# Gated recurrence: two chunks' outputs as one product over all rows with zeros between them, scores by four chunks with equal sub-blocks together

## The chip, the cores and the metric

The kernel runs on one core of a Trainium2 chip. The metric is the device time of one execution in microseconds (us). TensorE (PE in the profile; its weight loads are shown apart as PEld) multiplies, VectorE (DVE), ScalarE (ACT) and GpSimd (POOL) work on elements, SyncE (SP) issues most transfers. PE writes its results to PSUM, eight banks of 512 f32 columns by 128 rows, from where ACT and DVE fetch them.

## The reference

One step of a two-layer streaming encoder: layer 0 is a gated linear recurrence (HGRN2), layer 1 a sparse attention, each followed by a convolutional feed-forward net. The step has 1024 new frames of one stream (the prompt) and 16 frames of each of eight running streams. The change touches the recurrence of layer 0 alone, eight heads with keys and values of 128. Cut to what matters (the reference walks in blocks of 32 frames; any block length gives the same result):

```python
def step(S, xs):                       # one block of frames, per head
    qb, kb, vb, gb = xs
    G = jnp.cumsum(gb, axis=2)
    diff = G[:, :, :, None, :] - G[:, :, None, :, :]
    decay = jnp.exp(jnp.where(tri[:, :, None], diff, -jnp.inf))
    A = jnp.einsum('bhtk,bhsk,bhtsk->bhts', qb, kb, decay)          # scores
    o = jnp.einsum('bhts,bhsv->bhtv', A, vb) \
        + jnp.einsum('bhtk,bhkv->bhtv', qb * jnp.exp(G), S)         # outputs
    G_last = G[:, :, -1:, :]
    S_new = jnp.exp(G_last[:, :, 0, :])[..., None] * S + jnp.einsum(
        'bhsk,bhsv->bhkv', kb * jnp.exp(G_last - G), vb)            # state
    return S_new, o
```

The outputs are normed, gated, and projected with an output matrix.

## The kernel before

The frames lie along the columns: 1024 of the prompt as 16 chunks of 64 (`NC`, `CH`), then 128 of the running streams. The function `hgrn_phase` runs a loop over h from 0 to 9, written out, and each round (a pass here) does three things on PE, interleaved: the four projections of head h from the normed input (f, values, q, gate; `W.block`, `values_part`), the recurrence of head h − 1, and the output projection of head h − 2 (`out_unit`, 24 units of 128 output rows by 384 columns). So passes 1 to 7 have projections and a recurrence, passes 2 to 8 a recurrence and output units, and pass 8 has no projections.

There is no scheduler: each engine runs its own `body(h)` in the order of the code, and semaphores (`hold`) tie the engines together. On PE a pass runs as follows.

- L739 turns the decayed keys `k_end`; ACT copies the result to `k_endT` (L499).
- The scores (`attend`, L742 to L748). A chunk's 64 × 64 score block is made in four sub-blocks of 16 query columns, because the keys are scaled to the middle of the sub-block (`k_mid`). Sub-block i_ has 16 (i_ + 1) keys: a product of 128 contraction rows, 16, 32, 48 or 64 weight columns and 16 moving columns. The result lies with the keys along the rows of the bank `rb[3]`: an even chunk in rows 0 to 63, an odd one in rows 64 to 127, at the same columns. Chunk by chunk all four sub-blocks are made; after each two chunks two output units follow (L763 to L769). A unit is three products (L292 to L294: high by high, high by low, low by high) and writes one of three banks `lin[0]` to `lin[2]`; unit n waits until DVE has added unit n − 3 to `x` (`add_out`, L602 to L606).
- L771 makes the scores of the running streams and reports `att_done`; DVE then masks the scores into `attT` (L598: even chunks' rows, then odd ones', then L600 for the streams) while PE makes the last eight units.
- L780 and L784 make the states' increments; DVE chains the 16 states (L636, L639), while PE projects f of head h (72 products).
- L798, then the outputs (L814 to L822): for each chunk a product of the values with its masked scores (L818: 64 contraction rows, the upper or lower half, by 64 columns) and, but for chunk 0, one of the state before it with the decayed queries (L820: 128 rows by 64 columns) on top. Even chunks go to bank `rb[1]`, odd ones to `rb[2]`. After each four chunks one part of the next values' projection follows (`values_part`, 12 products). L824 and L827 make the streams' outputs and report `o_done`.
- Two more value parts; then L836 sums the squares of the outputs, which ACT has made from the banks (L520), L843 turns the values, and the projections of q and gate follow, 72 products each.

DVE meanwhile makes the next head's decay in a row after L798: new stream states (L649), a reciprocal (L656), a scan (L663), then the exponents of `k_mid` (L673, after `o_done`, since `states` lies in the same memory) up to `k_end` (L681); ACT takes their exponential (L531). At the end of a pass DVE makes the gate (L716), then spreads the streams' values (L611), and only then adds the first unit.

An f32 product runs in two passes and leaves two records on PE and two on PEld; the projections' halves (`hi`, `lo`, type fp32r) and the turns leave one. The line numbers in all rows are those of the code below.

Of the kernel before, what the change touches and what calls it, by code (L numbers as in the profile page):

```python
# [27 lines left out]
P = 128  # L28
# [3 lines left out]
T_PROMPT = 1024  # L32
# [5 lines left out]
PT = NT - 1  # L38
# [29 lines left out]
class Space:  # L68
# [5 lines left out]
    def take(self, name, shape, dtype=F32, at=None):  # L74
        size = int(np.prod(shape[1:])) * (2 if dtype == BF16 else 4)
        size = (size + 31) // 32 * 32
        if at is None:
            at = self.at
            self.at += size
            assert self.at <= self.end, (name, self.at - self.end)  # L80
        t = self.nc.alloc_sbuf_tensor_at(name, list(shape), dtype, offset=at)
        t_at[name] = at
        return t
# [228 lines left out]
def hgrn_phase(nc, env, x):  # L312
# [8 lines left out]
    tmp1, tmp2 = take("hg_tmp1", [P, T]), take("hg_tmp2", [P, T])  # L321
    q_dec = take("hg_q_dec", [P, T])
    q_mid = take("hg_q_mid", [P, T])
    k_end = take("hg_k_end", [P, T])
    k_endT = take("hg_k_endT", [P, NT, P])
    turn_rows = k_endT[:, :, :].rearrange("p t c -> p (t c)")
    vals = take("hg_v", [P, NT, P])
    gate = take("hg_gate", [P, T])
    attT = take("hg_attT", [P, PT * CH])
    attTs = take("hg_attTs", [P, P])  # L330
    k_mid = take("hg_k_mid", [P, NC * SB * NS * (NS + 1) // 2])
    states = take("hg_states", [P, NC, P], at=t_at["hg_k_mid"])
# [18 lines left out]
    with ExitStack() as ctx:  # L351
# [18 lines left out]
        later = Ahead(nc, env, "ff0", env["ffn_first"][0], t_at["hg_raw"], acc_at=env["ff_y_hi"], sq_at=env["ff_a_ext"],  # L370
                      slots=12, direct=4)
        ADDED = (HEADS - 1) * KB * G
        block = ctx.enter_context(nc.Block())

        def k_at(i):
            return NC * SB * i * (i + 1) // 2
# [6 lines left out]

        def o_parts(buf):

            chunks = buf[:, 0:T_PROMPT].rearrange("p (c two t) -> p c two t", two=2, t=CH)
            banks = [(chunks[:, :, n], rb[1 + n][:, :].rearrange("p (c t) -> p c t", t=CH)) for n in range(2)]
            return banks + [(buf[:, T_PROMPT:T], rb[3][:, 0:T_SAMPLE])]

        def units_before(h):  # L390
# [176 lines left out]
        def _(dve):  # L567
# [19 lines left out]
            def body(h, par0):  # L587
                r = h - 1

                def mask_scores(half_):  # L590
                    if half_ == 0:
                        hold(dve, att_done, r + 1, tk)
                    if half_ < 2:
                        for i in range(NS):
                            rows = slice(half_ * CH, half_ * CH + SB * (i + 1))
                            dst = attT[rows, :].rearrange("p (c t) -> p c t", t=CH)[:, :, i * SB:(i + 1) * SB]
                            src = rb[3][rows, :].rearrange("p (c t) -> p c t", t=CH)[:, :, i * SB:(i + 1) * SB]
                            dve.tensor_tensor(dst, src, spread(tri[rows, i * SB:(i + 1) * SB].unsqueeze(1), dst.shape), ALU.mult)  # L598
                    else:
                        dve.tensor_tensor(attTs[:, :], rb[4][:, 0:P], own[:, :], ALU.mult).then_inc(att_masked, 1)  # L600
# [121 lines left out]
        def _(pe):  # L722
# [6 lines left out]
            def body(h, par0):  # L729
# [9 lines left out]
                        i = pe.transpose(rb[t // 4][:, t % 4 * P:(t % 4 + 1) * P], k_end[:, t * P:(t + 1) * P], ident[:, :])  # L739
                    i.then_inc(turned, 1)  # L740

                def attend(c):  # L742
                    rows, col = c % 2 * CH, c // 2 * CH
                    for i_ in range(NS):
                        n = SB * (i_ + 1)
                        at = k_at(i_) + c * n
                        pe.matmul(rb[3][rows:rows + n, col + i_ * SB:col + (i_ + 1) * SB], k_mid[:, at:at + n],
                                  q_mid[:, c * CH + i_ * SB:c * CH + (i_ + 1) * SB], start=True, stop=True)  # L748

                def out_unit(n):  # L750
                    nb, g = divmod(n, G)
                    if n == 0:
                        hold(pe, n_dve, (h - 2) * 2 + 2, tk)
                        hold(pe, W.lo_done, slab_base(h) + 1, tk)
                    if n < G and has(h, 2, 9):
                        hold(pe, act_evac, h * 12 - 2 + n, tk)
                    else:
                        hold(pe, dve_evac, (h - 2) * 24 + n - 2, tk)
                    W.product(pe, lin[g][:, 0:GT], par0, nb * P, o_hi[:, g * GT:(g + 1) * GT],
                              o_lo[:, g * GT:(g + 1) * GT], True, True).then_inc(W.units, 1)  # L760

                out_here = has_out and has(h, 2, 10)
                for c in range(0, NC, 2):  # L763
                    if has(h, 1, 9):
                        attend(c)
                        attend(c + 1)
                    if out_here:
                        out_unit(c)
                        out_unit(c + 1)  # L769
                if has(h, 1, 9):  # L770
                    pe.matmul(rb[4][:, 0:P], k_mids[:, :], q_mid[:, T_PROMPT:T], start=True, stop=True).then_inc(att_done, 1)  # L771
                if out_here:
# [38 lines left out]
                    if late:  # L811
                        i.then_inc(W.units, 1)

                for c in range(NC):  # L814
                    if has(h, 1, 9):
                        rows = slice(c % 2 * CH, (c % 2 + 1) * CH)
                        out = rb[1 + c % 2][:, c // 2 * CH:(c // 2 + 1) * CH]
                        pe.matmul(out, vals[rows, c // 2, :], attT[rows, c // 2 * CH:(c // 2 + 1) * CH], start=True, stop=c == 0)  # L818
                        if c:
                            pe.matmul(out, states[:, c - 1, :], q_dec[:, c * CH:(c + 1) * CH], start=False, stop=True)  # L820
                    if has(h, 0, 8) and c % 4 == 3:
                        values_part(c // 4)  # L822
                if has(h, 1, 9):
                    pe.matmul(rb[3][:, 0:P], vals[:, NT - 1, :], attTs[:, :], start=True, stop=False)  # L824
                    hold(pe, s_in, (r + 1) * 16, tk)
# [2038 lines left out]
```

## Time and profile before

| | |
|---|---|
| median of 3 runs | 3704.69 us (3702.85 to 3707.26) |
| span of the profiled execution | 3705.3 us |
| TensorE with work | 3475.8 us, 94% of the span |
| weight loads | 3081.9 us, 83% |
| VectorE with work | 2123.1 us, 57% |
| ScalarE with work | 1170.8 us, 32% |

The span runs from the first to the last instruction. It lies between the times of the runs, so nothing of size lies around it. The shares are means over ten phases; the recurrence is the first, up to about 865 us. Matmuls are pipelined, and a record of PE begins when the product is taken up and ends when its last column is out: a record can last 0.3 us while the next begins after 0.17. So the time that a product costs is read from start to start, not from the records' lengths. The granted clock is given in shares of 2.4 GHz: 1.00 is 2.4 GHz, 0.50 is 1.2 GHz, and what lies between is a mean over a stretch.

### The profile page before, as it was taken

How to read it: one execution, taken by the hardware profiler on the slowest of the kernel's cores; microseconds unless marked ns; L12 is line 12 of the kernel's file. 1: busy time of each engine (PE TensorE's matmuls, PEld its weight loads, DVE VectorE, ACT ScalarE, POOL GpSimd, SP SyncE). 2: the span in 40 equal slices, each digit the busy share in tenths (PEclk: the TensorE clock that was granted, in tenths of full speed). 3: DMA queues.
4: the chain of work that ended last, by engine and by line, in shares of the span. 5: the costliest groups of instructions: out<-in, count | busy, mean ns of one | idle time of the engine just before them, and what ended most of it. 6: DMA issues, size and time to landing. Idle time of an engine off the chain costs nothing. (4 is left out here: it accounts for less than half of the span.)

```text
span 3705.3 us, 50524 instructions
## 1 busy us (share of the span) xinstructions
PE 3475.8 (94%) x19780; PEld 3081.9 (83%) x19780; DVE 2123.1 (57%) x3935; ACT 1170.8 (32%) x1961; POOL 238.5 (6%) x349
## 2 busy tenths in 40 slices
PE   5999999998999999999788977899989999999997
PEld 4898899987999999999762973454579999999996
DVE  5466665565545555556688666763334545555556
ACT  4233333334111111113236757673433111111112
POOL 3000000001000000002000011000001000000001
PEclk8899999998999999999858987899999999999998
DMA  2111111110111111112002220004421111111111
GB/s 92 35 41 36 41 41 36 37 40 26 40 40 46 46 40 41 40 40 106 21 1 91 78 73 19 12 32 159 171 103 43 40 40 45 41 46 41 41 40 65
DMA packets 57360, 191.70 MB, mean 52 GB/s; under 512 B 7017, under 2 KB 23409, under 8 KB 52529
## 3 DMA queue, kind: packets, MB, share of 16 engines
q1 hardware_dynamic: 52992, 167.89, 13.7%
q0 software_dynamic: 4144, 20.71, 1.5%
q8 instruction: 156, 2.56, 0.3%
q14 instruction: 68, 0.55, 0.1%
HBM read 166.64 MB, written 21.93 MB: 51 GB/s over the span
## 5 line engine op out<-in xcount | busy, mean ns | idle before, releaser
L292 PE MATMUL ff1lin<-ff1h_hi,ff1w_hi 128*128 128x384 f32 x1056 | 354.7, 336 | 7.3 <-DVE ff1w_lo L286 6.0
L292 PE MATMUL ff0lin<-ff0h_hi,ff0w_hi 128*128 128x384 f32 x1056 | 353.8, 335 | 4.4 <-DVE ff0w_lo L286 4.4
L294 PE MATMUL ff1lin<-ff1h_hi,ff1w_lo 128*128 128x384 f32 x1056 | 353.9, 335 | 0.0
L293 PE MATMUL ff1lin<-ff1h_lo,ff1w_hi 128*128 128x384 f32 x1056 | 353.9, 335 | 0.0
L293 PE MATMUL ff0lin<-ff0h_lo,ff0w_hi 128*128 128x384 f32 x1056 | 353.3, 335 | 0.0
L294 PE MATMUL ff0lin<-ff0h_hi,ff0w_lo 128*128 128x384 f32 x1056 | 353.2, 334 | 0.0
L292 PE MATMUL hg_lin<-hg_h_hi,hg_w_hi 128*128 128x384 f32 x768 | 271.4, 353 | 15.8 <-POOL hg_h_lo L165 14.4
L293 PE MATMUL hg_lin<-hg_h_lo,hg_w_hi 128*128 128x384 f32 x768 | 264.0, 344 | 0.0
L294 PE MATMUL hg_lin<-hg_h_hi,hg_w_lo 128*128 128x384 f32 x768 | 263.8, 344 | 0.0
L292 PEld LDWEIGHTS ff1lin<-ff1h_hi,ff1w_hi 128*128 128x128 f32 x1056 | 199.1, 189 | 9.3 <-DVE ff1w_lo L286 6.6
L292 PEld LDWEIGHTS ff0lin<-ff0h_hi,ff0w_hi 128*128 128x128 f32 x1056 | 198.7, 188 | 4.8 <-DVE ff0w_lo L286 4.7
L1138 DVE TENSOR_TENSOR x<-x,ff1lin 128x384 f32<-128x384 f32 x264 | 141.8, 553 | 102.8 <-PE ff1lin L294 101.8
L1138 DVE TENSOR_TENSOR x<-x,ff0lin 128x384 f32<-128x384 f32 x264 | 141.8, 552 | 102.5 <-PE ff0lin L294 101.6
L293 PEld LDWEIGHTS ff1lin<-ff1h_lo,ff1w_hi 128*128 128x128 f32 x1056 | 199.1, 189 | 0.1
L294 PEld LDWEIGHTS ff1lin<-ff1h_hi,ff1w_lo 128*128 128x128 f32 x1056 | 199.1, 188 | 0.0
L293 PEld LDWEIGHTS ff0lin<-ff0h_lo,ff0w_hi 128*128 128x128 f32 x1056 | 198.6, 188 | 0.1
L294 PEld LDWEIGHTS ff0lin<-ff0h_hi,ff0w_lo 128*128 128x128 f32 x1056 | 198.6, 188 | 0.0
L292 PE MATMUL ff1lin<-ff1y_hi,ff1w_hi 128*128 128x384 f32 x528 | 180.0, 341 | 2.5 <-DVE ff1w_lo L286 2.5
L292 PE MATMUL ff0lin<-ff0y_hi,ff0w_hi 128*128 128x384 f32 x528 | 179.9, 341 | 2.5 <-DVE ff0w_lo L286 2.5
L293 PE MATMUL ff1lin<-ff1y_lo,ff1w_hi 128*128 128x384 f32 x528 | 179.9, 341 | 0.0
L294 PE MATMUL ff1lin<-ff1y_hi,ff1w_lo 128*128 128x384 f32 x528 | 179.8, 340 | 0.0
L293 PE MATMUL ff0lin<-ff0y_lo,ff0w_hi 128*128 128x384 f32 x528 | 179.8, 340 | 0.0
(429 smaller groups left out, 7685.7 us busy)
## 6 DMA issues: line engine op xcount, KB each, us to landing
ff_raw<-in_weights SPq DMA_DIRECT2D x132, 512.0 KB, 3.5
hg_raw<-in_weights SPq DMA_DIRECT2D x40, 512.0 KB, 3.5
as_keys<-in_cache_k SPq DMA_DIRECT2D x16, 1024.0 KB, 4.9
as_vals<-in_cache_v SPq DMA_DIRECT2D x8, 2048.0 KB, 10.1
se_keys<-in_cache_ki SPq DMA_DIRECT2D x8, 1024.0 KB, 4.9
pb_raw<-in_weights SPq DMA_DIRECT2D x12, 512.0 KB, 3.5
x<-in_x SPq DMA_DIRECT2D x3, 1536.0 KB, 8.5
x_keep<-x POOLq DMA_DIRECT2D x1, 4608.0 KB, 18.3
```

Source lines behind the costliest of these rows:

```text
L292: pe.matmul(out, w_hi, x_hi, start=start, stop=False)
L293: pe.matmul(out, w_hi, x_lo, start=False, stop=False)
L294: return pe.matmul(out, w_lo, x_hi, start=False, stop=stop)
L1138: dve.tensor_tensor(xs, xs, lin[n % 6][:, 0:GT], ALU.add).then_inc(down_out, 1)
```

## The change

Three edits. The masked scores `attT` get 1024 columns in place of 512: a chunk's 64 columns have a place of their own, in rows 0 to 63 for an even chunk and 64 to 127 for an odd one, and the other half of the rows stays at the zeros that a memset put there once. So the values of two chunks (128 rows) and their scores make one product of 128 columns, on top of which the two states' products come as before; the output of chunk c now lies in bank 1 + c // 8, in the chunks' order. Second, the scores are made for four chunks at a time, sub-block 0 of all four, sub-block 1 of all four, then 2, then 3, and four output units follow. Third, `k_end` moves to the place of `tmp1` in SBUF. No semaphore is added or removed.

```diff
-    k_end = take("hg_k_end", [P, T])
+    k_end = take("hg_k_end", [P, T], at=t_at["hg_tmp1"])
...
-    attT = take("hg_attT", [P, PT * CH])
+    attT = take("hg_attT", [P, T_PROMPT])
...
+        WEAVE = 4
...
-            chunks = buf[:, 0:T_PROMPT].rearrange("p (c two t) -> p c two t", two=2, t=CH)
-            banks = [(chunks[:, :, n], rb[1 + n][:, :].rearrange("p (c t) -> p c t", t=CH)) for n in range(2)]
+            banks = [(buf[:, n * BANK:(n + 1) * BANK], rb[1 + n][:, :]) for n in range(2)]
...
-                            dst = attT[rows, :].rearrange("p (c t) -> p c t", t=CH)[:, :, i * SB:(i + 1) * SB]
+                            dst = attT[rows, :].rearrange("p (c two t) -> p c two t", two=2, t=CH)[:, :, half_, i * SB:(i + 1) * SB]
...
-                def attend(c):
+                def attend(c, i_):
                     rows, col = c % 2 * CH, c // 2 * CH
-                    for i_ in range(NS):
-                        n = SB * (i_ + 1)
-                        at = k_at(i_) + c * n
-                        pe.matmul(rb[3][rows:rows + n, col + i_ * SB:col + (i_ + 1) * SB], k_mid[:, at:at + n],
-                                  q_mid[:, c * CH + i_ * SB:c * CH + (i_ + 1) * SB], start=True, stop=True)
+                    n = SB * (i_ + 1)
+                    at = k_at(i_) + c * n
+                    pe.matmul(rb[3][rows:rows + n, col + i_ * SB:col + (i_ + 1) * SB], k_mid[:, at:at + n],
+                              q_mid[:, c * CH + i_ * SB:c * CH + (i_ + 1) * SB], start=True, stop=True)
...
-                for c in range(0, NC, 2):
+                for c0 in range(0, NC, WEAVE):
                     if has(h, 1, 9):
-                        attend(c)
-                        attend(c + 1)
+                        for subs in ((0, 1), (2, 3)):
+                            for i_ in subs:
+                                for c in range(c0, c0 + WEAVE):
+                                    attend(c, i_)
                     if out_here:
-                        out_unit(c)
-                        out_unit(c + 1)
+                        for n in range(c0, c0 + WEAVE):
+                            out_unit(n)
...
-                for c in range(NC):
+                def pair_out(k):
+
+                    out = rb[1 + k // 4][:, k % 4 * P:(k % 4 + 1) * P]
+                    pe.matmul(out, vals[:, k, :], attT[:, k * P:(k + 1) * P], start=True, stop=False)
+                    for c in (2 * k, 2 * k + 1):
+                        if c:
+                            pe.matmul(out[:, c % 2 * CH:(c % 2 + 1) * CH], states[:, c - 1, :], q_dec[:, c * CH:(c + 1) * CH],
+                                      start=False, stop=c % 2 == 1)
+
+                for k in range(PT):
                     if has(h, 1, 9):
-                        rows = slice(c % 2 * CH, (c % 2 + 1) * CH)
-                        out = rb[1 + c % 2][:, c // 2 * CH:(c // 2 + 1) * CH]
-                        pe.matmul(out, vals[rows, c // 2, :], attT[rows, c // 2 * CH:(c // 2 + 1) * CH], start=True, stop=c == 0)
-                        if c:
-                            pe.matmul(out, states[:, c - 1, :], q_dec[:, c * CH:(c + 1) * CH], start=False, stop=True)
-                    if has(h, 0, 8) and c % 4 == 3:
-                        values_part(c // 4)
+                        pair_out(k)
+                    if has(h, 0, 8) and k % 2 == 1:
+                        values_part(k // 2)
```

The first place is the score stretch on PE at the start of a pass, after the turns of `k_end` (L739). The rows are instructions in their order (one row for a product, whatever its records), with the size of the result: 48x16 is sub-block 2. Before:

```order
L739 MATMUL hg_rec<-c_ident,hg_k_end 128x128 x9
L747 MATMUL hg_rec<-hg_q_mid,hg_k_mid 16x16
L747 MATMUL hg_rec<-hg_q_mid,hg_k_mid 32x16
L747 MATMUL hg_rec<-hg_q_mid,hg_k_mid 48x16
L747 MATMUL hg_rec<-hg_q_mid,hg_k_mid 64x16
```

The same four follow for the second chunk, and then two units. In the changed kernel, from the same turns on:

```order
L739 MATMUL hg_rec<-c_ident,hg_k_end 128x128 x9
L746 MATMUL hg_rec<-hg_q_mid,hg_k_mid 16x16 x4
L746 MATMUL hg_rec<-hg_q_mid,hg_k_mid 32x16 x4
L746 MATMUL hg_rec<-hg_q_mid,hg_k_mid 48x16 x4
L746 MATMUL hg_rec<-hg_q_mid,hg_k_mid 64x16 x4
L292 MATMUL hg_lin<-hg_o_hi,hg_w_hi 128x384
```

The sixteen products of four chunks stand by size, and the first of four units (L292) comes behind all of them in place of behind eight.

The second place is the start of the outputs on PE, the first four chunks of a head, here with the banks' numbers (`hg_rec1` is `rb[1]`). Before:

```order
L798 MATMUL hg_rec0<-hg_v_own_94,hg_k_endT_86 128x512
L818 MATMUL hg_rec1<-hg_attT_89,hg_v_87 128x64
L818 MATMUL hg_rec2<-hg_attT_89,hg_v_87 128x64
L820 MATMUL hg_rec2<-hg_q_dec_83,hg_states_92 128x64
L818 MATMUL hg_rec1<-hg_attT_89,hg_v_87 128x64
L820 MATMUL hg_rec1<-hg_q_dec_83,hg_states_92 128x64
L818 MATMUL hg_rec2<-hg_attT_89,hg_v_87 128x64
L820 MATMUL hg_rec2<-hg_q_dec_83,hg_states_92 128x64
```

In the changed kernel the same four chunks (L799 there is L798 of before, L818 the product over all rows, L821 that of a state):

```order
L799 MATMUL hg_rec0<-hg_v_own_94,hg_k_endT_86 128x512
L818 MATMUL hg_rec1<-hg_attT_89,hg_v_87 128x128
L821 MATMUL hg_rec1<-hg_q_dec_83,hg_states_92 128x64
L818 MATMUL hg_rec1<-hg_attT_89,hg_v_87 128x128
L821 MATMUL hg_rec1<-hg_q_dec_83,hg_states_92 128x64 x2
L292 MATMUL hg_lin0<-hg_h_hi_75,hg_w_hi_78 128x384
```

Seven products have become five, all into one bank, and between L799 and the values' products (L292) that follow none has 64 contraction rows any more.

## Rows read from the trace of the kernel before

**Rows 1.** The page, busy time, share of the span and instructions by engine.

```profile
PE 3475.8 (94%) x19780; PEld 3081.9 (83%) x19780; DVE 2123.1 (57%) x3935; ACT 1170.8 (32%) x1961; POOL 238.5 (6%) x349
```

**Rows 2.** Windows: output stretches of five passes, then a score stretch.

```profile
core 0: us, PE busy (x) PEld busy (x) DVE busy (x) ACT busy (x) POOL busy (x), PEclk, DMA share, GB/s
151.80:176.50 24.70, 24.70 (x114) 21.61 (x113) 15.51 (x14) 5.18 (x7) 0.54 (x1) 0.79 0.12 42
347.50:367.20 19.70, 19.70 (x115) 17.15 (x114) 15.51 (x14) 4.83 (x6) 0.53 (x1) 1.00 0.16 54
538.10:562.50 24.40, 24.40 (x114) 21.82 (x113) 15.51 (x14) 4.85 (x6) 0.53 (x1) 0.79 0.13 44
638.10:660.60 22.50, 22.50 (x113) 19.71 (x113) 15.51 (x14) 4.87 (x6) 0.53 (x1) 0.86 0.14 47
826.30:845.30 19.00, 19.00 (x66) 15.54 (x66) 2.15 (x8) 0.00 (x0) 0.53 (x1) 0.50 0.07 28
307.00:331.10 24.10, 23.37 (x203) 19.73 (x202) 17.27 (x35) 2.21 (x5) 0.00 (x0) 1.00 0.07 22
```

**Rows 3.** Timeline of PE, one score round: start us, us, engine, line, records merged.

```profile
307.02 1.10 PE L747 MATMUL hg_rec<-hg_q_mid,hg_k_mid 128*16 128x16 f32 x16
308.05 0.44 PE L292 MATMUL hg_lin<-hg_o_hi,hg_w_hi 128*128 128x384 f32 x1
...
308.86 0.33 PE L293 MATMUL hg_lin<-hg_o_lo,hg_w_hi 128*128 128x384 f32 x1
309.03 0.34 PE L294 MATMUL hg_lin<-hg_o_hi,hg_w_lo 128*128 128x384 f32 x1
309.30 0.28 PE L747 MATMUL hg_rec<-hg_q_mid,hg_k_mid 128*16 128x16 f32 x4
```

**Rows 4.** Timeline of PE, the same chunk, cut at 309.55 and at 309.7.

```profile
309.30 0.42 PE L747 MATMUL hg_rec<-hg_q_mid,hg_k_mid 128*16 128x16 f32 x5
309.30 0.58 PE L747 MATMUL hg_rec<-hg_q_mid,hg_k_mid 128*16 128x16 f32 x8
```

**Rows 5.** Groups by shape, PE: operands, records | busy us, mean ns | idle.

```profile
L747 PE MATMUL hg_rec<-hg_q_mid,hg_k_mid 128*64 128x16 f32 x256 | 35.4, 214 | 0.0
...
L747 PE MATMUL hg_rec<-hg_q_mid,hg_k_mid 128*32 128x16 f32 x256 | 28.0, 185 | 0.0
```

**Rows 6.** Timeline of the weight loads, two of L2203 (attention, values).

```profile
2306.58 0.14 PEld L2203 LDWEIGHTS ap_bank<-ap_probs_t,at_v 128*64 128x64 f32 x2 [0.28 <-issue]
```

**Rows 7.** Groups by shape, weight loads.

```profile
L2203 PEld LDWEIGHTS ap_bank<-ap_probs_t,at_v 128*64 128x64 f32 x288 | 17.0, 144 | 29.6 <-issue 25.3 <-ACT ap_probs_t L2257 3.4
```

**Rows 8.** Timeline of DVE, the first additions of a pass.

```profile
309.63 1.02 DVE L606 TENSOR_TENSOR x<-x,hg_lin 128x384 f32<-128x384 f32 x2
```

**Rows 9.** Timeline of PE, start of the outputs.

```profile
347.55 0.44 PE L818 MATMUL hg_rec<-hg_attT,hg_v 64*128 64x64 f32 x4
347.92 0.43 PE L820 MATMUL hg_rec<-hg_q_dec,hg_states 128*128 128x64 f32 x2
348.28 0.43 PE L818 MATMUL hg_rec<-hg_attT,hg_v 64*128 64x64 f32 x2
```

**Rows 10.** Timeline of PE, the streams' outputs, in one pass and in the last.

```profile
366.95 0.38 PE L824 MATMUL hg_rec<-hg_attTs,hg_v 128*128 128x128 f32 x2
367.17 1.86 PE L827 MATMUL hg_rec<-hg_q_dec,hg_s_old 128*128 128x16 f32 x16
...
845.26 3.43 PE L827 MATMUL hg_rec<-hg_q_dec,hg_s_old 128*128 128x16 f32 x16
```

**Rows 11.** Timelines of DVE, ACT and PE, end of the outputs [idle before <-releaser].

```profile
369.06 3.03 DVE L673 TENSOR_TENSOR hg_k_mid<-hg_G 128x256 f32<-128x256 f32 x4 [4.32 <-PE hg_rec L827]
...
373.35 0.28 DVE L681 TENSOR_TENSOR hg_k_end<-hg_G 128x128 f32<-128x128 f32 x1
...
369.06 1.25 ACT L520 ACTIVATE hg_o_work<-hg_rec 128x512 f32<-128x512 f32 x3 [3.95 <-PE hg_rec L827]
...
377.67 2.35 ACT L531 ACTIVATE hg_k_mid<-hg_k_mid 128x2560 f32<-128x2560 f32 x1
...
373.13 1.02 PE L836 MATMUL hg_rec<-hg_o_work,c_ones_v 128*128 128x512 f32 x2
```

## The prediction

> **What bounds the kernel now.** I read the page's shares of busy time first: TensorE has work in 94% of the span [rows 1], so a cut of its time counts wherever nobody else ends last. Then I cut the gated recurrence into its passes (L739 opens one) and looked at the two stretches that the change touches, by a table of windows. In the output stretch (L818, L820 and four parts of the next head's values) PE is busy for all of its 19.7 us in an undisturbed pass [rows 2]; four of the seven passes of this form read 19.6 to 19.7 at a granted clock of 1.00. The other three take 24.7, 24.4 and 22.5 us at 0.79, 0.79 and 0.86: parts of them ran at 1.2 GHz instead of 2.4. The last pass has no values beside the outputs and runs its 19.0 us wholly at 1.2 GHz. The score stretch runs at 1.00 in all seven passes that have it beside the output projection (one row stands for them). There the timeline shows PE alternating 16 short records (eight products, since an f32 product leaves two records) with six of the projection; one round takes 307.02 to 309.30, 2.28 us [rows 3], and later ones 2.3. Nobody is waited for in it. So both stretches are PE's own time.
>
> **The scores, now.** Of the 2.28 us, the 16 records take 308.05 − 307.02 = 1.03, 0.52 per chunk. Six dense records at 0.17 (308.86 to 309.03) take 1.04; the rest, about 0.2, is entry and exit: 309.03 to 309.30 is 0.27 where 0.17 is the pitch [rows 3]. Inside a chunk the first four records (16 and 32 weight columns) are done after 0.28; one lasts 0.18, so the fourth starts 0.10 after the first, a step of 0.03 [rows 3 to 5]. The fifth, the first with 48 columns, is done at 0.42 and lasts 0.21: it starts at 0.21, a step of 0.11. The eighth starts at 0.58 − 0.21 = 0.37, so wide ones step by 0.055. The next chunk starts at 0.52, a step of 0.15. A change between the narrow and the wide shapes thus costs about 0.08 to 0.10 beyond the step, and a chunk has two.
>
> **The scores, after.** Four chunks go together: 16 narrow records, 16 wide ones, one change inside, one at the end. The trace has no product of these shapes whose neighbour writes the other half of the output rows, which now nearly all neighbours do; so I bound it. One after another: 15 × 0.03 + 0.11 + 15 × 0.055 + 0.15 = 1.55. In pairs: half of the steps, 0.9. The nearest row is L2203, also with 128 contraction rows and 64 columns and with the two halves in turn: its two loads are both done after 0.14, the length of one [rows 6, 7]. I take pairs, rounded up to 1.0 for the shortest records. Four chunks and four units are then 1.0 + 2.08 + 0.2 = 3.3 in place of 4.6: 1.3 saved, four times a pass, 5.2.
>
> The Trainium skill speaks against this pairing. Its page "TensorE: Matmul & The Clock Gate", part 3, "The mechanism", says that a weight load overlaps matmuls in flight only where the row group differs; here all rows are shared and only the columns differ. By that rule the group takes the 1.55, by the row on L2203 the 1.0; the L2203 row does not agree with the rule, and no row shows it for these shapes.
>
> Not all of the 5.2 is kept. Three accumulators (`hg_lin`) turn; unit 3 needs the addition of unit 0, and DVE starts that at 309.63, straight behind the gate product and L611, whatever PE does [rows 8]; two take 1.02, so the first ends at about 310.15. PE would reach unit 3 at 307.02 + 1.0 + 0.1 + 3 × 0.52 = 309.7: a new wait of 0.5. Behind it only PE's own row is queued; the next additions (0.5 each, four in 3.3 us) keep up, and the two waits for DVE among the last eight units stay. I take 0.7 off: **4.5 per pass**, seven passes, 31.5. In the first pass there are no units between; 16 × 0.52 = 8.3 becomes 3.7: 4.6. Sum **36**. One after another it is 4 × 0.75 = 3.0 less 0.2, and 2.2 in the first pass: 22.
>
> **The outputs.** Now L818 (64 contraction rows) and L820 (128) alternate, and two records take 0.365 (347.92 to 348.28) [rows 9]. A pair of chunks is 4 × 0.365 = 1.46; the first pair, without a state for chunk 0, 348.28 − 347.55 = 0.73. After, a pair is one product of 128 columns and two of 64, six records of one shape. That shape stands in the trace: L824 (128 columns) and L827 (16 columns), both with 128 rows and 128 weight columns. L824's two records take 0.22 to the next start; 16 of L827 take 1.86, the last of them 0.26, so 0.11 a record in both [rows 10]. The new ones lie between these two in columns. Pair: 6 × 0.11 = 0.66; first pair 0.44. Saved: 7 × 0.80 + 0.29 = **5.9 per pass**. The bounds: a step of 0.16 for the 64-column records would take 1.5 from this; edges to the dense records that no longer change shape give up to 0.4. The zero rows cost nothing of their own: one product of two records replaces two of four. Seven passes: 41.3. In the last pass 62 records take 18.2 (19.0 less four of 0.21) at 1.2 GHz; 46 at the 0.21 that L827 has there are 9.7: **8.5** [rows 2, 10], all of it on the path, since that pass has no other product to run meanwhile. Sum **50**.
>
> **Who is late next.** 5.9 us earlier, PE asks for the sums of squares (L836) at 367.2 instead of 373.1 [rows 11]. DVE's k_mid (L673) and ACT's squares (L520) now sit idle for 4.32 and 3.95 us until L827; their other inputs were there at 364.74 and 365.11. L520 would run from 365.11 to 366.4, 0.8 before PE asks. k_mid starts 4.3 earlier, not 5.9. Its group (to the end of L681) takes 4.6, and ACT's exponential (L531), which needs it and moves with PE, starts 8.6 after L673 now and 7.0 after it then. So nothing takes the 5.9 back, by a margin of 0.8.
>
> **The rest.** The wider score tile costs one longer memset outside the loop. k_end in the place of tmp1 adds no wait: the transposes that read it (L739) are already waited for before tmp1 is written again. ACT and DVE read the output banks in as many instructions of as many elements. DMAs, SP and POOL keep their order.
>
> **The clock.** The three disturbed output stretches lose 5.0 + 4.7 + 2.8 = **12.5** us against 19.7 [rows 2]. In such a stretch PE spends 11 of 19.7 us on records that stand mostly for loads and shape changes. After, it is 5 of 13.8 us, a smaller share than the 1.25 of 2.3 in the score rounds, which ran at 1.00. I expect the 12.5 back.
>
> **Sum.** 36 + 50 + 12.5 = 98.5. The profiled execution has a span of 3705.3, 0.6 above the median of the runs (3704.69) and inside their spread, so the prediction is 3705.3 − 98.5 = **3607**.
>
> **The rivals.**
> *No pairing*: scores give 22, the sum is 84.5, 3621. For it: no row has these shapes. Against: L2203. 17%. It is what the page's rule above would bring.
> *The clock stays low* in three passes: 3607 + 12 = 3619, and with no pairing 3634. For it: the new stretch still has short records, and four passes with the same work had no loss, so the rows do not show what decides. 13% and 5%.
> *A change of column half drains like a change of shape*: 16 changes in each of 32 groups at 0.08 are 41 us; the serial scores' 22 become −19, and the time is 3705 − 50 + 19 − 12 = 3662. Against: L2203 changes halves at every product. 4%. The page "TensorEngine Tiling (Array Packing)", "Key Properties", says that changing the tile alone does not drain; L2203 agrees.
> *Waits take it back*, so that DVE or ACT end last in each pass and under 7 us are left: for it only the margin of 0.8 at L836; against it the idle times in [rows 11]. 3%.
> *Slower, by the clock*: if PE ran the new stretches at 1.2 GHz they would take twice their length. They are 13.8 + 13.8 us in each of seven passes, 194 in all; without the clock's gain the change brings 86. It is slower by over 7 us when 48% of these stretches run at the low level; at 60% the time is 3705 − 86 + 116 = 3735. For it: all three disturbed stretches of [rows 2] lie here. Against: their dense share rises. 2%.
>
> **How the numbers follow.** My forecast has 56%; its own range is 3597 to 3616 (0.9 to 1.2 per group of scores, 4.4 to 6.3 per pass of outputs, a few us of clock in later phases). The range of 3595 to 3634 also holds the two rivals next to it and both together, about 90%. About 0.2% (7 us) is what a measurement of this kernel can tell from no change. All cases but the last two are faster: 0.95; same 0.03; slower 0.02.
>
> **What would show it.** In the profile after: 32 score records in 1.0 us (1.55 without pairing); a wait of about 0.5 for DVE's addition before unit 3; six output records in 0.66; output stretches of 13.8 us at 1.00 in all seven passes, and about 10.5 in the last; L520 idle for next to nothing before L827; a pass about 10 us shorter from one L739 to the next. I am wrong if the output records step by 0.16, if PE waits before L836, or if the clock in the score stretches falls below 1.00.

## The result and the profile after

The changed kernel takes 3594.89 us (median of 4 runs, 3592.98 to 3595.34) against 3704.74 before: a ratio of 0.970, 95% interval 0.9687 to 0.9715. A second set of five runs gave 3594.08. The profiled span is 3593.3, 112.0 less than before. The forecast of 3607 had the direction and most of the terms right, but between the spans it was 13.5 us too little, and the time lies 0.1 us below its range of 3595 to 3634.

L746 is now the scores' line (L747 before), L799 stands for L798, L821 for L820, L830 and L833 for L824 and L827, L842 for L836. First the page's engine line of the changed kernel, beside [rows 1]:

```profile
PE 3357.1 (93%) x19636; PEld 3001.4 (84%) x19652; DVE 2122.1 (59%) x3935; ACT 1169.4 (33%) x1961; POOL 238.4 (7%) x349
```

PE's work fell by 119 us and its share hardly: it is still the engine with the most work. Next the windows, beside [rows 2]: output stretches of passes 1, 5 and 6, the three that were slowed before, that of the last pass, a part of a score stretch, and in the last two rows the scores of the first pass and what follows them up to the outputs.

```profile
core 0: us, PE busy (x) PEld busy (x) DVE busy (x) ACT busy (x) POOL busy (x), PEclk, DMA share, GB/s
143.00:156.90 13.90, 13.90 (x100) 13.84 (x98) 12.06 (x13) 3.56 (x4) 0.54 (x1) 1.00 0.09 38
480.30:494.20 13.90, 13.90 (x99) 13.81 (x98) 12.04 (x13) 3.57 (x4) 0.53 (x1) 1.00 0.10 39
564.60:578.50 13.90, 13.90 (x99) 13.78 (x97) 12.01 (x13) 3.57 (x4) 0.53 (x1) 1.00 0.09 38
727.70:737.20 9.50, 8.25 (x65) 8.11 (x63) 2.16 (x8) 1.21 (x3) 0.53 (x1) 0.86 0.13 55
280.00:300.00 20.00, 19.28 (x204) 16.81 (x203) 15.74 (x38) 1.06 (x1) 0.00 (x0) 1.00 0.09 28
117.80:125.20 7.40, 5.13 (x143) 4.54 (x141) 4.56 (x11) 3.07 (x6) 0.00 (x0) 1.00 0.01 2
125.20:142.20 17.00, 17.00 (x106) 16.20 (x107) 6.64 (x17) 0.98 (x2) 0.59 (x1) 0.90 0.11 35
```

The first pass's scores in the kernel before:

```profile
117.90:133.00 15.10, 12.82 (x143) 11.28 (x141) 4.56 (x11) 3.07 (x6) 0.00 (x0) 0.63 0.00 1
```

The output stretch is 13.9 us at 1.00 in every pass that has values beside it. The last one is no longer at 0.50 throughout. Nor are the first pass's scores: from its L739 to the states' increments (L780, now L781) they took 15.1 us at 0.63 and take 7.4 at 1.00. The clock still falls there, but only behind the scores: 0.90 over the 17.0 us that follow is 3.4 us at 1.2 GHz.

PE's timeline in the scores of pass 2: start us, us, engine, line, records merged, idle before and releaser.

```profile
191.91 0.92 PE L746 MATMUL hg_rec<-hg_q_mid,hg_k_mid 128*16 128x16 f32 x32
192.76 0.44 PE L292 MATMUL hg_lin<-hg_o_hi,hg_w_hi 128*128 128x384 f32 x1
...
194.28 0.34 PE L294 MATMUL hg_lin<-hg_o_hi,hg_w_lo 128*128 128x384 f32 x1
195.13 0.44 PE L292 MATMUL hg_lin<-hg_o_hi,hg_w_hi 128*128 128x384 f32 x1 [0.52 <-DVE x L606]
...
195.86 0.92 PE L746 MATMUL hg_rec<-hg_q_mid,hg_k_mid 128*16 128x16 f32 x32
...
199.02 0.92 PE L746 MATMUL hg_rec<-hg_q_mid,hg_k_mid 128*16 128x16 f32 x32
```

192.76 − 191.91: a group of 32 records takes 0.85; a round of four chunks and four units, 195.86 to 199.02, takes 3.16 (two of 2.3 before, [rows 3]). Unit 3 waits for DVE: L292 starts 0.85 after L294 in place of 0.17, so 0.68 are lost, once per pass. The outputs, from the first pair after the first values:

```profile
230.59 0.38 PE L818 MATMUL hg_rec<-hg_attT,hg_v 128*128 128x128 f32 x2
230.81 0.56 PE L821 MATMUL hg_rec<-hg_q_dec,hg_states 128*128 128x64 f32 x4
231.20 0.44 PE L818 MATMUL hg_rec<-hg_attT,hg_v 128*128 128x128 f32 x2
231.48 0.56 PE L821 MATMUL hg_rec<-hg_q_dec,hg_states 128*128 128x64 f32 x4
231.84 0.42 PE L292 MATMUL hg_lin<-hg_h_hi,hg_w_hi 128*128 128x384 f32 x1
```

Two pairs take 231.84 − 230.59 = 1.25, so the six records of one 0.61 and 0.64 (a pair took 1.46 before, by [rows 9]). Last the end of the outputs, beside [rows 11], in the timelines of PE, DVE and ACT:

```profile
241.07 1.86 PE L833 MATMUL hg_rec<-hg_q_dec,hg_s_old 128*128 128x16 f32 x16
...
242.13 2.55 DVE L663 TENSOR_TENSOR_SCAN hg_G<-hg_keep,hg_tmp 128x1152 f32<-128x1152 bf16 x1
244.84 1.90 DVE L673 TENSOR_TENSOR hg_k_mid<-hg_G 128x256 f32<-128x256 f32 x3 [0.16 <-issue]
...
244.96 0.58 ACT L520 ACTIVATE hg_o_work<-hg_rec 128x512 f32<-128x512 f32 x1
...
247.03 1.02 PE L842 MATMUL hg_rec<-hg_o_work,c_ones_v 128*128 128x512 f32 x2
```

The idle 4 us before L673 and L520 are gone: both now start behind DVE's scan (L663), which ends at 244.68, 1.8 us after L833, and PE's L842 does not wait for the squares.

From one L739 to the next an undisturbed pass takes 84.33 us in place of 95.32, first and last not counted; passes 5 and 6 of before, with slow output stretches, took 100.02 and 98.43. The first pass went from 92.6 to 72.9, the last from L739 to the sums of squares from 59.7 to 40.5.

### The profile page after: what moved, and what is told of

It is laid out like the page before. It is cut to its first block and busy times, and to the rows that moved or that the text cites. A ratio compares the mean times of both kernels' runs of the same rounds, so it can differ in the third digit from the quotient of the medians.

```text
span 3593.3 us, 50252 instructions
## 1 busy us (share of the span) xinstructions
PE 3357.1 (93%) x19636; PEld 3001.4 (84%) x19652; DVE 2122.1 (59%) x3935; ACT 1169.4 (33%) x1961; POOL 238.4 (7%) x349
## 5 line engine op out<-in xcount | busy, mean ns | idle before, releaser
L292 PE MATMUL ff1lin<-ff1h_hi,ff1w_hi 128*128 128x384 f32 x1056 | 354.7, 336 | 7.4 <-DVE ff1w_lo L286 6.0
L292 PE MATMUL ff0lin<-ff0h_hi,ff0w_hi 128*128 128x384 f32 x1056 | 353.9, 335 | 4.4 <-DVE ff0w_lo L286 4.4
L294 PE MATMUL ff1lin<-ff1h_hi,ff1w_lo 128*128 128x384 f32 x1056 | 353.8, 335 | 0.0
L294 PE MATMUL ff0lin<-ff0h_hi,ff0w_lo 128*128 128x384 f32 x1056 | 353.3, 335 | 0.0
L292 PE MATMUL hg_lin<-hg_h_hi,hg_w_hi 128*128 128x384 f32 x768 | 266.1, 346 | 16.8 <-POOL hg_h_lo L165 15.4
L294 PE MATMUL hg_lin<-hg_h_hi,hg_w_lo 128*128 128x384 f32 x768 | 258.8, 337 | 0.0
L292 PEld LDWEIGHTS ff1lin<-ff1h_hi,ff1w_hi 128*128 128x128 f32 x1056 | 199.0, 188 | 9.3 <-DVE ff1w_lo L286 6.6
L292 PEld LDWEIGHTS ff0lin<-ff0h_hi,ff0w_hi 128*128 128x128 f32 x1056 | 198.7, 188 | 4.8 <-DVE ff0w_lo L286 4.7
L294 PEld LDWEIGHTS ff1lin<-ff1h_hi,ff1w_lo 128*128 128x128 f32 x1056 | 199.0, 188 | 0.0
L294 PEld LDWEIGHTS ff0lin<-ff0h_hi,ff0w_lo 128*128 128x128 f32 x1056 | 198.6, 188 | 0.0
L292 PE MATMUL ff0lin<-ff0y_hi,ff0w_hi 128*128 128x384 f32 x528 | 180.0, 341 | 2.5 <-DVE ff0w_lo L286 2.5
L292 PE MATMUL ff1lin<-ff1y_hi,ff1w_hi 128*128 128x384 f32 x528 | 179.9, 341 | 2.5 <-DVE ff1w_lo L286 2.5
L294 PE MATMUL ff1lin<-ff1y_hi,ff1w_lo 128*128 128x384 f32 x528 | 179.9, 341 | 0.0
L294 PE MATMUL ff0lin<-ff0y_hi,ff0w_lo 128*128 128x384 f32 x528 | 179.8, 340 | 0.0
```

The source lines that it names most:

```text
L292: pe.matmul(out, w_hi, x_hi, start=start, stop=False)
L294: return pe.matmul(out, w_lo, x_hi, start=False, stop=stop)
```

## The experiments

All are edits of the changed kernel unless said otherwise; none leaves out work. "A pass" is an undisturbed one, L739 to L739, in the profile.

| run | median us | ratio to before (95%) | a pass | last pass, first output to streams |
|---|---|---|---|---|
| before | 3704.7 | | 95.32 | 18.37 |
| changed | 3594.9 | 0.970 (0.9687 to 0.9715) | 84.33 | 6.08 |
| scores alone | 3659.9 | 0.987 (0.9853 to 0.9886) | 90.37 | 18.37 |
| outputs alone | 3641.8 | 0.982 (0.9807 to 0.984) | 89.29 | 9.71 |
| a product per chunk | 3618.8 | 0.976 (0.9746 to 0.9778) | 86.11 | 13.12 |
| halves apart in a group | 3605.2 | 0.973 (0.9712 to 0.9745) | 85.26 | 6.51 |
| one half per group | 3618.2 | 0.977 (0.9751 to 0.9781) | 86.20 | 6.38 |
| outputs, last pass's scores | 3633.6 | 0.981 (0.9792 to 0.9822) | 89.30 | 6.19 |
| groups of eight | 3585.0 | 0.968 (0.9668 to 0.9694) | 82.85 | 6.26 |
| eight, masks earlier | 3585.4 | 0.968 (0.9663 to 0.969) | 82.95 | 5.93 |
| all sixteen | 3590.0 | 0.969 (0.9673 to 0.97) | 83.23 | 9.71 |

**Each edit alone.** The kernel before with the new loop over the scores, and the changed kernel with the loop of before (this is the second's edit, cut):

```diff
-                for c0 in range(0, NC, WEAVE):
...
+                for c in range(0, NC, 2):
+                    if has(h, 1, 9):
+                        for c_ in (c, c + 1):
+                            for i_ in range(NS):
+                                attend(c_, i_)
...
```

> The kernel before with the scores in the new order alone; outputs as before. The theory: the two edits add up, and each brings back the clock of its own stretches. Scores bring 5.0 us in each of seven passes (the stretch from L739 to the states' increments was 25.2 and is 20.2 with the whole change), 7.7 in the first pass's scores and 1.3 behind them: 44, so about 3661. The output stretches of three passes stay at 0.79 to 0.86 and the last one at 0.50. Rival A: only my priced 36 come, because the first pass's clock hangs on the outputs: 3669. Rival B: the clock of the three output stretches and of the last pass is set by what runs ahead of them, the scores: then 12.5 and some 9 more go, 3640.

> The changed kernel with the scores in the order of before (chunk by chunk, two chunks and two units). The theory: outputs bring 6.0 us in each of seven passes, the 12.5 of the three slowed stretches, and 14.3 in the last pass, which returns to 2.4 GHz by its own denser products: 69, so about 3636. The first pass's scores stay at the low clock (15.0 us from L739 to the increments). Rival A: the last pass needs the new scores for its clock: only 8.5 there, 3642. Rival B: the three stretches need them too: 3654.

The scores alone brought 46 us: 3659.9 against the theory's 3661. Its windows are the outputs of passes 1, 6, 7 and 8, and in the last row the scores of the first pass:

```profile
143.50:164.90 21.40, 21.40 (x116) 18.63 (x116) 15.51 (x14) 4.79 (x6) 0.54 (x1) 0.92 0.14 49
596.80:618.30 21.50, 21.50 (x117) 18.96 (x116) 15.51 (x14) 4.81 (x6) 0.53 (x1) 0.92 0.14 50
688.70:713.20 24.50, 24.50 (x115) 21.89 (x114) 15.51 (x14) 4.84 (x6) 0.53 (x1) 0.79 0.13 44
778.20:797.00 18.80, 18.80 (x65) 15.37 (x65) 2.16 (x8) 0.00 (x0) 0.53 (x1) 0.50 0.07 28
118.20:125.60 7.40, 5.12 (x143) 4.54 (x141) 4.56 (x11) 3.07 (x6) 0.00 (x0) 1.00 0.01 2
```

The first pass's scores run at 1.00; the outputs of three passes are still slowed, and those of the last one run at 0.50. The three are not those of before, though: passes 1, 6 and 7 in place of 1, 5 and 6, and they lose some 8 us in place of 12.5. So which stretches are slowed is not fixed by the outputs alone, and part of the agreement with 3661 is luck; the four runs lie from 3651.8 to 3662.9.

The outputs alone brought 64 where the theory had 69: rival A's 3642. Its windows of an output stretch, of the last one and of the first pass's scores show why:

```profile
509.50:523.50 14.00, 14.00 (x100) 13.90 (x98) 12.13 (x13) 3.67 (x4) 0.53 (x1) 1.00 0.10 39
771.80:782.00 10.20, 10.20 (x49) 10.14 (x48) 2.15 (x8) 0.00 (x0) 0.53 (x1) 0.50 0.12 51
119.70:135.10 15.40, 13.12 (x145) 11.60 (x145) 4.56 (x11) 3.06 (x6) 0.00 (x0) 0.65 0.00 1
```

All seven output stretches run at 1.00, so rival B is out; the first pass's scores stay slow; and the last pass's outputs, with the same 46 records as in the changed kernel, stay at 0.50. The first two clocks hang on the edit of their own stretch; for the last pass's that edit is not enough. Its 46 records take 9.71, a saving of 8.66: the forecast's 8.5 at the low clock.

**The last pass's clock.** The kernel with the outputs alone changed, and the new order of scores in pass 8 (the edit is of the changed kernel, cut):

```diff
-                for c0 in range(0, NC, WEAVE):
-                    if has(h, 1, 9):
+                for c0 in range(0, NC, WEAVE) if h == 8 else ():
+                    if has(h, 8, 9):
...
+                for c in range(0, NC, 2) if h != 8 else ():
...
```

> The kernel with the outputs alone changed, and the new order of scores in the last pass alone. There the last pass's 46 records stayed at 1.2 GHz (9.71 us from the first output product to the streams' one, 5.31 from there to the sums of squares; with both edits 6.08 and 3.48). The theory: what PE did in the same pass just ahead, the scores, decides whether the clock is back in time: 5.0 for the scores and 5.4 for the clock, 3642 to 3631. Rival A: the outputs stay low, because earlier passes matter too, or because it is decided by chance from run to run: 3637.

3633.6, between the theory's 3631 and rival A's 3637. In the profiled execution (3631.0, the shortest of four) the clock came back as the theory says: the outputs took 6.19, and 3.48 from there to the sums of squares, as in the changed kernel. PE's timeline shows where:

```profile
765.14 0.95 PE L829 MATMUL hg_rec<-hg_q_dec,hg_states 128*128 128x64 f32 x4
765.89 0.58 PE L826 MATMUL hg_rec<-hg_attT,hg_v 128*128 128x128 f32 x2
766.31 0.56 PE L829 MATMUL hg_rec<-hg_q_dec,hg_states 128*128 128x64 f32 x4
766.70 0.44 PE L826 MATMUL hg_rec<-hg_attT,hg_v 128*128 128x128 f32 x2
```

Four records take 0.75 at first (765.14 to 765.89) and 0.39 behind (766.31 to 766.70). That the scores decide it is not shown, though: two runs below have them in the new order and stay low, and one profile on each side does not rule out rival A's chance.

**Shape or number of products?** One product per chunk, over all 128 rows with the zeros, in place of one per pair:

```diff
-                    out = rb[1 + k // 4][:, k % 4 * P:(k % 4 + 1) * P]
-                    pe.matmul(out, vals[:, k, :], attT[:, k * P:(k + 1) * P], start=True, stop=False)
                     for c in (2 * k, 2 * k + 1):
+                        out = rb[1 + k // 4][:, k % 4 * P + c % 2 * CH:k % 4 * P + (c % 2 + 1) * CH]
+                        pe.matmul(out, vals[:, k, :], attT[:, c * CH:(c + 1) * CH], start=True, stop=c == 0)
...
```

> The changed kernel, but with one product of the values per chunk (128 contraction rows, half of them against zeros, 64 columns) in place of one per pair: 62 records in place of 46 in each pass, all with the same rows and weight columns. The theory: what the outputs lost before was mostly the change between 64 and 128 contraction rows, so a record costs 0.11 whatever it holds: 16 x 0.11 = 1.8 per pass, 14 in eight passes, about 3609, and the last pass still reaches 2.4 GHz. Rival A: the number of products is what counts; 62 records cost what they cost before, 42 in seven passes, 3637, and with the last pass at 1.2 GHz 3651. Rival B: each start of a new sum in PSUM costs more than an addition; then the extra records cost over 0.15 each, over 3614.

Its timeline in pass 3, and in the last pass the window of the outputs:

```profile
316.33 0.39 PE L821 MATMUL hg_rec<-hg_q_dec,hg_states 128*128 128x64 f32 x2
316.55 0.39 PE L819 MATMUL hg_rec<-hg_attT,hg_v 128*128 128x64 f32 x2
316.77 0.39 PE L821 MATMUL hg_rec<-hg_q_dec,hg_states 128*128 128x64 f32 x2
...
740.80:754.00 13.20, 13.20 (x64) 13.16 (x62) 2.15 (x8) 0.00 (x0) 0.53 (x1) 0.50 0.10 40
```

Two records take 0.22, whichever line they are from: 0.11 each, against 0.18 in [rows 9]. The banks are another difference: before, the next chunk's product goes to the other bank. But that is not what cost: in the kernel before, L820 to the other bank's L818 takes 0.36 (347.92 to 348.28, [rows 9]), and from that L818 to L820 in the same bank it is 0.37:

```profile
348.65 0.43 PE L820 MATMUL hg_rec<-hg_q_dec,hg_states 128*128 128x64 f32 x2
```

A pass is 1.78 longer than in the changed kernel, 16 records at 0.11; rivals A and B are both out. So of the 5.94 us that the outputs gave per pass, 4.15 came from the single shape, with as many products as before, and 1.79 from the smaller number. The 3618.8 missed the 3609 by 9.8, mostly because the last pass stayed at 1.2 GHz: its outputs took 7.0 more than in the changed kernel, of which 1.8 was forecast, and 1.8 went behind them.

**Do the halves run in pairs?** Same products, same changes of shape, but the even chunks of a group ahead of the odd ones; and, stricter, groups that hold one kind alone (the second's edit):

```diff
-                                for c in range(c0, c0 + WEAVE):
+                                for c in range(c0 // 8 * 8 + c0 // 4 % 2, c0 // 8 * 8 + 8, 2):
```

> The changed kernel, but inside a group of four chunks the two even chunks come first and then the two odd ones, for the narrow sub-blocks and again for the wide ones: the same products, the same two changes of shape, but neighbours now write the same half of the output rows except at one place in each half of the group. The theory: the pairs of records 6 ns apart come from the halves in turn; apart, the 32 records take about 15 x 0.03 + 0.11 + 15 x 0.05 + 0.14 = 1.45 in place of 0.85, less some 0.1 at the two places: 0.5 more in each of 32 groups, 16 us, about 3611. Rival: the pairs come from equal shapes alone, not from the halves; then a group stays at 0.85 and the time at 3595. The first pass should keep its 2.4 GHz; if it falls back, up to 4 more.

> The changed kernel, but the first group of scores takes chunks 0, 2, 4 and 6, the second 1, 3, 5 and 7, and so on: all 32 records of a group write the same half of the output rows; shapes in the same order as in the changed kernel. It asks the question of the run with halves apart again, where the odd chunks' records still started between the even ones'. The theory: with no other half near, a group takes the steps that the records of one half show there, 0.21 + 0.26 for the narrow ones, 0.11, 0.79 for the wide ones and 0.14: 1.5 in place of 0.85. The first group's 0.65 goes into the wait of 0.68 for DVE that is there anyway, so 3 x 0.65 = 1.95 in each of seven passes and 2.6 in the first: 16, about 3611 (the forecast's rival without pairing, priced at 1.55 per group). Rival: pairs also form between other records of the same half; then under 6, at most 3601.

One group in the first, then in the second:

```profile
198.37 1.23 PE L746 MATMUL hg_rec<-hg_q_mid,hg_k_mid 128*16 128x16 f32 x32
199.53 0.44 PE L292 MATMUL hg_lin<-hg_o_hi,hg_w_hi 128*128 128x384 f32 x1
```

```profile
203.42 1.55 PE L746 MATMUL hg_rec<-hg_q_mid,hg_k_mid 128*16 128x16 f32 x32
204.90 0.45 PE L292 MATMUL hg_lin<-hg_o_hi,hg_w_hi 128*128 128x384 f32 x1
```

0.85 with the halves in turn, 1.16 with them apart, 1.48 with one half alone. The last is near the forecast's 1.55 of no pairing, and its cost of 1.87 per pass the theory's 1.95: pairing is shown. The 1.16 was a miss (1.35 expected): with both halves in a group, more of them overlap than the neighbours at the two places, and the time was 3605.2 where 3611 was expected. The 3618.2 is above the 3611, though the profiled execution took 3612.1 at a mean clock of 0.951; the three others took 3618.0 to 3619.7 at 0.949 and have no trace. Span times clock is the same in all four within 0.1%, so the 6 us are probably the clock's. The last pass alone loses 5.2 when its clock stays low (9.71 and 5.31 in place of 6.38 and 3.48), but where the three lost them is not known.

**Larger groups.** The wait before unit 3 and the changes of shape suggest fewer groups:

```diff
-        WEAVE = 4
+        WEAVE = 8
```

and, for the second, the streams' scores ahead of the last eight chunks' units and the masks behind additions 10, 14 and 18 (cut):

```diff
-                        for n in (NC + 2 * part, NC + 2 * part + 1):
+                        for n in range(EARLY + 4 * part, EARLY + 4 * part + 4):
...
```

> The changed kernel with groups of eight chunks and eight units in place of four. The theory: in the changed kernel PE waits 0.68 before unit 3 in each of seven passes, because DVE's first addition starts at its own time; with eight chunks ahead it reaches unit 3 only 0.85 later, and the wait is gone. Two entries, exits and changes of shape per pass go too, some 0.27 each. DVE has two idle stretches of 1.0 between additions and can follow. About 1.2 in seven passes and 0.5 in the first: 9, from 3595 to 3586. Rival: DVE, which has no idle time in the last eight units, ends last; then those give back what the first ones gain, and the time stays within 3 of 3595.

> As the one with groups of eight, and the streams' scores right behind the last group, before the last 16 units, so that DVE can mask the scores between earlier additions (three parts, behind additions 10, 14 and 18 in place of 16, 18 and 20). The theory: the stalls of 0.41 and 0.97 among the last eight units come from the masks that stand between their additions; spread out, some 0.8 of them goes: 0.8 in seven passes, 5 to 6 below the one with groups of eight, 3580. Rival: the masks only move the same stalls to earlier units, as DVE has as much to do: within 2 of it.

> The changed kernel once more, beside the one with all sixteen chunks in one group and more runs than before: 3595, within 2, and 84.3 from one pass to the next in six passes.

> The changed kernel with all sixteen chunks' scores ahead of all 24 units. The theory: per group that goes, an entry, an exit and a change of shape go, some 0.27; against groups of eight one group fewer. But unit 0 is now done only some 5.0 after the pass begins, where DVE could start its additions at 3.7; DVE has 15.2 of work from its first addition to its last, so the last one ends 20.2 after the start, where in the changed kernel it ends at 20.9. So the time falls by 0.7 in seven passes, and 0.8 in the first: 3589, above the 3585 of groups of eight. Rival: only PE's own products count, and a group fewer brings its 0.27 in eight passes beyond groups of eight: 3583.

PE's waits in one pass, first the changed kernel, then groups of eight, eight with the masks earlier, and all sixteen (us in total, times, longest; a wait counts from the end of the record before):

```profile
PE hg_lin L292 <- DVE x L606: 1.2, 2, 0.6
```

```profile
PE hg_lin L292 <- DVE x L606: 0.7, 1, 0.7
```

```profile
PE hg_lin L292 <- DVE x L606: 0.9, 2, 0.6
```

```profile
PE hg_lin L292 <- DVE x L606: 1.3, 2, 0.7
```

Groups of eight take 1.48 off a pass and the wait before unit 3 away: 3585.0, the best here, as the theory said, with runs from 3581.9 to 3594.2. The interval of its ratio to before just overlaps that of the changed kernel; the pass lengths, equal within 0.04 in six passes, do not. Moving the masks moved the stalls and won nothing, the rival's answer. The reason stands in DVE's timeline of groups of eight:

```profile
191.88 3.06 DVE L606 TENSOR_TENSOR x<-x,hg_lin 128x384 f32<-128x384 f32 x6
...
197.63 4.22 DVE L606 TENSOR_TENSOR x<-x,hg_lin 128x384 f32<-128x384 f32 x8 [0.63 <-PE hg_lin L294]
...
205.64 1.98 DVE L606 TENSOR_TENSOR x<-x,hg_lin 128x384 f32<-128x384 f32 x4
```

From 191.88 to 207.62 (205.64 + 1.98) DVE is idle for 0.63 alone, so it now sets the end of this stretch, in either order of the masks. With all sixteen ahead the additions start later, and a pass is 0.4 longer than with eight: 1.1 better than the changed kernel where 0.7 was expected, and 3590.0 where it was 3589. The changed kernel once more gave its 3594.1 and 84.3 a pass, as expected. With all sixteen the last pass stayed at 1.2 GHz in the profile, as the table shows.

## Why the prediction was off, point by point

| term | forecast | measured |
|---|---|---|
| scores, seven passes | 31.5 (4.5 each) | 35 (5.0 each) |
| scores, first pass | 4.6 | 7.7, and 1.3 from there to the outputs |
| outputs, seven passes | 41.3 (5.9 each) | 41.6 (5.94 each) |
| outputs, last pass | 8.5 | 12.3, and 1.8 in the streams' outputs |
| clock, three slowed stretches | 12.5 | 12.5 (4.7, 4.7, 3.1) |
| sum | 98.5 | 112.2, against 112.0 between the spans |

**The step that failed** is the one that priced the last pass's outputs: "46 at the 0.21 that L827 has there". It held the clock of before for the stretch, and in the changed kernel the last pass came back to 2.4 GHz 2 us into it: 5.6 us too little, with the streams' outputs behind. At the low clock the price itself was right (8.66 in the run with the outputs alone). The second step of this kind is the first pass, whose scores (16 × 0.52) were taken at the price of other passes: [rows 2] does not hold that stretch, which ran at 0.63. That is 4.4 too little. The clock was counted as a gain in three stretches and held fixed in the two others that the change touches.

**The scores.** The 1.0 per group was 0.85, and a round 3.16 in place of 3.3. Four rounds give 5.8, less the wait of 0.68 (forecast 0.5) and 0.1 more: 5.0. The step was right and 0.5 too careful, seven times over, 3.5 us of the miss. "No pairing" is refuted by the run with one half per group. The rule that the page "TensorE: Matmul & The Clock Gate" of the Trainium skill gives in part 3, "The mechanism" (a load overlaps only where the row group differs), does not hold for these column halves: 0.85 with the halves in turn, 1.48 without. That a change of tile alone does not drain (the Trainium skill's "TensorEngine Tiling (Array Packing)", "Key Properties") agrees with the same 0.85.

**The outputs.** 0.11 a record, 0.61 and 0.64 a pair (forecast 0.66), 13.9 us at 1.00 (13.8): as forecast. Shape and number were not parted there; the run with a product per chunk does it.

**Waits.** L842 does not wait, and L520 and k_mid start as early as the other inputs let them: nothing was taken back.

**The clock.** In the three slowed stretches it came back in full, and the outputs' edit does that: in all ten profiles with the new outputs, the product per chunk included, all seven stretches run at 1.00. The forecast's reason, the smaller share of short records, no run tests apart from the edit. What decides in the last pass stays open. There PE stands idle for 5.7 us before L799, waiting for the states. Windows of that idle time, of the first output products and of the rest, in the changed kernel:

```profile
720.20:725.80 5.60, 0.00 (x0) 0.00 (x0) 4.63 (x14) 0.00 (x0) 0.00 (x0) 0.75 0.00 0
725.90:729.70 3.80, 3.80 (x12) 2.77 (x13) 1.72 (x7) 0.00 (x0) 0.54 (x1) 0.50 0.05 17
729.80:737.20 7.40, 6.15 (x55) 6.05 (x54) 0.34 (x2) 1.21 (x3) 0.53 (x1) 0.96 0.17 71
```

and with all sixteen chunks ahead, the idle time and all that follows:

```profile
714.60:720.20 5.60, 0.01 (x1) 0.00 (x0) 4.63 (x14) 0.00 (x0) 0.00 (x0) 0.89 0.00 0
720.30:737.10 16.80, 15.53 (x66) 14.39 (x66) 2.16 (x8) 1.23 (x3) 1.08 (x2) 0.50 0.09 35
```

and the idle time with the outputs alone changed:

```profile
764.30:769.99 5.69, 0.01 (x2) 0.01 (x1) 4.67 (x14) 0.00 (x0) 0.00 (x0) 0.94 0.00 0
```

In all three it falls while PE is idle; in the first it is back within the outputs, in the others, with the same products behind the same idle time, it is not. Of the nine profiles with these 46 records it came back in seven, not in these two. What parts them is when it fell. The mean clock of the whole idle time tells it: 0.75 means half of it at 1.2 GHz. In the seven the mean is 0.72 to 0.83, so the clock had been low for 1.9 to 3.2 us when PE took up L799; in the two it is 0.88 and 0.94, so for 1.4 and 0.7 us. An early fall is not enough by itself: at 0.76 the kernel before, with its old outputs, stayed low, and at 0.83 the product per chunk with its 62 records. No run varies the moment of the fall alone, so whether the scores move it, or it comes by chance, is not shown. So 5.6 us of the gain, and of the miss, hang on something that no run here controls.

## What to carry to other kernels

The short f32 products here are paid by the record and by the change of shape, not by their moving columns (16, 64 and 128 all cost 0.11 at 128 weight columns): make neighbours equal in rows and weight columns, pad with zeros if need be, and let those of up to 64 weight columns write different halves of the output rows in turn. When a change makes PE's products in a stretch shorter, read the granted clock of every stretch that it touches, the first and the last pass too, and price both levels. After such a gain look at who supplies PE: here DVE's additions set how large a group is worth it.

## What the runs showed of the hardware

- Products that alternate between 64 and 128 contraction rows cost 0.18 a record, and 0.11 with 128 rows throughout, for as many records (62). With one change per two records a change costs about 0.15 (0.365 − 0.22), more than a record.
- These f32 records with 128 weight columns take 0.11 from start to start at 2.4 GHz with 64 or 128 moving columns, and 0.21 at 1.2 GHz.
- Two halves of the output rows overlap also where their products are not neighbours in the program: 1.16 for a group with the halves apart, against 1.48 with one half alone. Records of the two halves even pass each other: with the halves apart, the odd chunks' first record starts 6 ns behind the even chunks' fifth (194.541 and 194.535 us in the trace), ahead of three that stand before it in the program.
- In the last pass PE is idle for 5.7 us, and within it the clock fell to 1.2 GHz in all twelve profiles. Behind it, the same 46 records of outputs ran at that level for all of their 9.7 us in two of nine profiles, with PE never idle, and in the other seven the clock was back 1.8 to 3.0 us into them.
